# A hybrid attention and state-space layer on eight cores: rotary product, order of the first tiles, and split decay sums changed together

### What is the reference?

```python
hn = rms_norm(h, norm_mix_pre)
q_c, kv_c, k_pe, z, xbc, dt_raw = split_cols(hn @ w_in, IN_SPLITS)
# attention: q = rms_norm(q_c) @ w_uq, q_pe rotated; kv = rms_norm(kv_c) @ w_ukv, k_pe rotated
s = einsum(q_nope, k_nope) + einsum(q_pe, k_pe)        # causal softmax, then times v
# rotation: [x1*cos - x2*sin, x1*sin + x2*cos], x1 and x2 the halves of 64 channels
# state space: dt = softplus(dt_raw + bias), A = -exp(A_log)
Acs = cumsum(dt * A)
decay_in = exp(where(causal, Acs[l] - Acs[s], -inf))
y = einsum(C B^T * decay_in, xs*dt) + einsum(C, state) * exp(Acs) + D * xs
h = h + rms_norm(concat(rms_norm(attn), ssm) @ w_out)
h = h + rms_norm(conv_ffn(rms_norm(h)))
```

### Which lines change?

- `vec` and the weights `kd` and `kv0` are issued by ScalarE; x comes in five transfers (tiles 0, 1, 2-3, 4-5, 6-7).
- ScalarE makes all eight upper parts of x and only then the squares; VectorE lowers x and adds the squares after.
- `kd` and `kv0` go through x together; `kv1` takes banks 4 and 5, the sum of squares moves into it, and the swap waits for kv0's copy.
- Rotation of q: two matmuls of 64 columns with the same weight, to both halves of the partitions; one product with cos and sin; the swapped rows of k go to the other 64 partitions (one more matmul pair and one copy), and the score product adds both over 128 rows.
- The sums of dt go in between rotary and nope.
- dt*A of the window is split into upper and lower, and the segment and sum products are fp32r, two each.
- `B0` comes before the first scores, `B1` before the second; B0's and xs0's, xs1's weights are split earlier on ScalarE and VectorE.

```diff
-            sp.dma_start(vec[:, :], vectors).then_inc(s_vec, 16)
-            sp.dma_start(x32[:, 0, :], x_t[:, 0, :]).then_inc(s_x[0], 16)
-            load(0)
-            for k in range(1, KD):
-                sp.dma_start(x32[:, k, :], x_t[:, k, :]).then_inc(s_x[k], 16)
-            load(1)
+            for k0, k1 in X_PARTS:
+                sp.dma_start(x32[:, k0:k1, :], x_t[:, k0:k1, :]).then_inc(s_x[k0], 16)
...
+            sc.dma_start(vec[:, :], vectors).then_inc(s_vec, 16)
+            for i in range(2):
+                sc.dma_start(block_of(STREAM[i][0]), weights[STREAM[i][0]]).then_inc(s_land[slot_at(i)], 16)
...
-            upper_upto(1)
+            upper_upto(2)
+            for k in range(KD):
+                sc.activation(sqk[k][:, :], x32[:, k, :], ACT.Square).then_inc(s_sq, 1)
...
+            act.wait_ge(s_kpesw, 1)
+            sc.activation(two(kpe_t[ROPE:P, :]), ps[ROPE:P, 2:4, 0:HALF], ACT.Copy, scale=-1.0).then_inc(s_kpe2, 1)
...
+            upper_upto(SPLIT_AT["B0"])
             sc.preload_act_table(ACT.Tanh)
...
+            upper_upto(SPLIT_AT["xs0"])
             act.wait_ge(*used("z7"))
...
+            upper_upto(SPLIT_AT["xs1"])
...
-            for dst, r in ((qpe, slice(0, ROPE)), (qpetmp, slice(ROPE, P))):
...
+            ve.tensor_tensor(qpe[:, :].rearrange("p (a h q) -> p a h q", a=2, q=WIN),
+                             pair(2).rearrange("p a (h q) -> p a h q", q=WIN),
+                             rope_w[:, :].unsqueeze(1).unsqueeze(1).broadcast_to([P, 2, HEADS // 2, WIN]), ALU.mult)\
+                .then_inc(s_qpe, 1)
...
-            tile("kd", follow_x=True)
+            part_of_tile("kd", range(0, 3))
+            part_of_tile("kv0", range(0, 3))
+            for k in range(3, KD):
+                part_of_tile("kd", range(k, k + 1))
+                part_of_tile("kv0", range(k, k + 1))
+            part_of_tile("kv1", range(0, 3))
             pe.wait_ge(s_ones, 2)
             pe.wait_ge(s_sqadd, KD - 1)
...
+            part_of_tile("kv1", range(3, KD))
...
+            pe.wait_ge(s_evac, TILE["kv0"] + 1)
...
-                            mm(ps[0:ROPE, 4 + h // 4, cols], w[:, w0:w0 + ROPE], q_c[:, k, :], start=first, stop=last)
-                            mm(ps[ROPE:ROPE + q, 4 + h // 4, cols], w[:, w0 + q:w0 + ROPE], q_c[:, k, :], start=first, stop=last)
-                            ins = mm(ps[ROPE + q:P, 4 + h // 4, cols], w[:, w0:w0 + q], q_c[:, k, :], start=first, stop=last)
+                            for half in range(2):
+                                ins = mm(ps[half * H:(half + 1) * H, 4 + h // 4, h % 4 * WIN:(h % 4 + 1) * WIN],
+                                         w[:, h * ROPE:(h + 1) * ROPE], q_c[:, k, :], start=k == 0 and h % 4 == 0,
+                                         stop=k == KQ - 1 and h % 4 == 3)
...
+                    if chunk == KQ:
+                        dt_sums()
+                        pe.wait_ge(s_kpe2, 1)
...
-                    ins = mm(ps[:, 6 + b, 0:4 * WIN], ones[0:WIN, :], acs_mov[:, h:h + 4, :], start=True, stop=True)
+                    mm(ps[:, 6 + b, 0:4 * WIN], ones_r[:, :], acs_hi[:, h:h + 4, :], start=True, stop=False)
+                    ins = mm(ps[:, 6 + b, 0:4 * WIN], ones_r[:, :], acs_lo[:, h:h + 4, :], start=False, stop=True)
...
+            tile("B0")
             pe.wait_ge(s_kvlo, 1)
             pe.wait_ge(s_qllo, KKV)
-            pe.wait_ge(s_amov, 1)
             scores(0)
-            tile("B0")
+            tile("B1")
```

More of the change, by code:

```diff
@@ L87 @@
 FFN = AT["up0"]
+X_PARTS = ((0, 1), (1, 2), (2, 4), (4, 6), (6, 8))
+X_PART = [k0 for k0, k1 in X_PARTS for _ in range(k0, k1)]
 def slot_at(i):
@@ L353, in layer @@
         WHOLE = ((0, HALF), (HALF, TOK))
-        TILES = [("kd", 80, 0), ("kv0", P, 2), ("kv1", P, 0), ("B0", P, 6), ("B1", P, 6)] + \
+        TILES = [("kd", 80, 0), ("kv0", P, 2), ("kv1", P, 4), ("B0", P, 0), ("B1", P, 6)] + \
                 [(f"xs{m}", P, 2 - 2 * (m % 2)) for m in range(XT)]
@@ L531, in _ @@
             act.wait_ge(s_ss, 1)
-            rstd(two(rstd_b[:, :]), pair(2), 1.0 / D, s_rstd)
-            upper_upto(2)
+            rstd(two(rstd_b[:, :]), pair(3), 1.0 / D, s_rstd)
             act.wait_ge(s_dtx, 1)
@@ L780, in _ @@
                     lower_upto(0)
[L781 to L784, removed]
-                    ve.tensor_tensor(sqsum[:, :], sqk[0][:, :] if k == 1 else sqsum[:, :], sqk[k][:, :], ALU.add)\
-                        .then_inc(s_sqadd, 1)
-            lower_upto(1)
+                if k == 2:
+                    lower_upto(1)
+            lower_upto(2)
+            for k in range(1, KD):
+                dve.wait_ge(s_sq, k + 1)
+                if k > 1:
+                    dve.wait_ge(s_sqadd, k - 1)
+                ve.tensor_tensor(sqsum[:, :], sqk[0][:, :] if k == 1 else sqsum[:, :], sqk[k][:, :], ALU.add)\
+                    .then_inc(s_sqadd, 1)
+            dve.wait_ge(s_xlo, KD)
+            step(ve.tensor_tensor(xg[:, :, :], xhi[:, :, TOK - CWIN:TOK].bitcast(F32), xlo[:, :, TOK - CWIN:TOK].bitcast(F32),
+                                  ALU.add))
             dve.wait_ge(s_rstd, 1)
@@ L981, in _ @@
             decayed(1)
+            lower_upto(SPLIT_AT["xs0"])
             dve.wait_ge(s_ztanh, 1)
@@ L1151, in turn, with part_of_tile, tile @@
                 return nc.tensor.transpose(out_ap, in_ap, ident[0:k, 0:k])
-            def tile(name, follow_x=False):
+            def part_of_tile(name, ks):
+                _, m, bank = TILES[TILE[name]]
+                hi, lo = split_ready(name)
+                for k in ks:
+                    pe.wait_ge(s_xlo, k + 1)
+                    for h, (c0, c1) in enumerate(WHOLE):
+                        out = ps[0:m, bank + h, 0:HALF]
+                        w = slice(k * m, (k + 1) * m)
+                        mm(out, hi[:, w], xhi[:, k, c0:c1], start=k == 0, stop=False)
+                        mm(out, hi[:, w], xlo[:, k, c0:c1], start=False, stop=False)
+                        ins = mm(out, lo[:, w], xhi[:, k, c0:c1], start=False, stop=k == KD - 1)
+                if k == KD - 1:
+                    ins.then_inc(s_used, 1)
+            def tile(name):
                 n = TILE[name]
@@ L1223, in _, with dt_sums @@
             pe.wait_ge(s_kpe, 1)
+            for h, (c0, c1) in enumerate(WHOLE):
+                ins = mm(ps[ROPE:P, 2 + h, 0:HALF], swap[:, :], kpe_t[0:ROPE, c0:c1], start=True, stop=True)
+            ins.then_inc(s_kpesw, 1)
+            def dt_sums():
+                pe.wait_ge(s_dtm, 1)
+                pe.wait_ge(s_gpost, 1)
+                for t in range(PAST):
+                    out = ps[:, 7, t * SH:(t + 1) * SH]
+                    for u in range(t, PAST):
+                        mm(out, (after if u == t else ones)[:, :], dtm[:, 1, u, :], start=u == t, stop=u == PAST - 1)
+                mm(ps[0:WIN, 7, PAST * SH:KEYT * SH], upto[:, :], smt[0:WIN, PAST, 32:48], start=True, stop=True)\
+                    .then_inc(s_suf, 1)
             chunk = 0
@@ L1239, in _ @@
                     chunk += 1
+                    if chunk == KQ:
+                        dt_sums()
+                        pe.wait_ge(s_kpe2, 1)
                 ins.then_inc(s_used, 1)
-            pe.wait_ge(s_dtm, 1)
-            pe.wait_ge(s_gpost, 1)
-            for t in range(PAST):
-                out = ps[:, 7, t * SH:(t + 1) * SH]
-                for u in range(t, PAST):
-                    mm(out, (after if u == t else ones)[:, :], dtm[:, 1, u, :], start=u == t, stop=u == PAST - 1)
-            mm(ps[0:WIN, 7, PAST * SH:KEYT * SH], upto[:, :], smt[0:WIN, PAST, 32:48], start=True, stop=True)\
-                .then_inc(s_suf, 1)
             pe.wait_ge(s_kvt, KKV)
```

103 lines of the change are left out of this document (48 added, 55 removed).

### What does the profiler show before the change?

How to read it: one execution, slowest core, us unless ns; L and a number is a source line. 1 busy time by engine, 2 the same in 40 slices (tenths; PEclk the granted TensorE clock), 3 DMA queues, 4 the chain that set the end, 5 groups by cost and what they waited for, 6 DMA issues and landing times.

```text
span 327.0 us, 8655 instructions; the slowest of 8 cores (314.5 to 327.0 us)
## 1 busy us (share of the span) xinstructions
PE 278.0 (85%) x3877; PEld 239.4 (73%) x3877; DVE 160.7 (49%) x352; ACT 79.1 (24%) x161; POOL 6.7 (2%) x26
## 2 busy tenths in 40 slices
PE   0889999499999999789999899996688977888772
PEld 0679868379976599689999899886686756766640
DVE  3876323443686403256988867120317333344443
ACT  3843300800233303325222012210222100010022
POOL 7000000000000000000000000000000000000000
PEclk9999999958996569979999999998769979999995
DMA  7995725701040049096320253999939999999801
GB/s 169 320 290 207 250 75 161 273 20 56 15 167 24 0 142 364 26 360 271 116 79 0 72 187 132 328 318 340 384 132 323 309 323 341 341 333 329 335 2 32
DMA packets 19038, 64.96 MB, mean 199 GB/s; under 512 B 2288, under 2 KB 2424, under 8 KB 19002
## 3 DMA queue, kind: packets, MB, share of 16 engines
q1 hardware_dynamic: 19002, 64.42, 58.6%
HBM read 64.15 MB, written 0.26 MB: 197 GB/s over the span
## 4 chain that ended last, share of the span: by engine, by line
PE 79%; DVE 8%; issue 7%; DMA 2%; ACT 2%; SPq 1%; DVEq 0%; ACTq 0%
PE ps L1525 14%; PE ps L1180 10%; PE ps L1164 8%; PE ps L1165 8%; PE ps L1166 8%; PE ps L1504 6%; PE ps L1151 4%; DMA x<-x_t_d 2%; PE ps L1411 2%; PE ps L1234 2%; PE ps L1284 2%; PE ps L1493 2%; PE ps L1235 2%; PE ps L1311 1%; PE ps L1373 1%
## 5 line engine op out<-in xcount | busy, mean ns | idle before, releaser
L1164 PE MATMUL ps<-x_hi,weights_hi 128*128 128x264 f32 (+1 forms) x208 | 63.6, 306 | 14.1 <-DVE weights_lo L750 11.7
L1165 PE MATMUL ps<-x_lo,weights_hi 128*128 128x264 f32 (+1 forms) x208 | 61.8, 297 | 0.0
L1166 PE MATMUL ps<-x_hi,weights_lo 128*128 128x264 f32 (+1 forms) x208 | 61.7, 297 | 0.0
L1525 PEld LDWEIGHTS ps<-x_t,block 128*64 128x64 f32 x1408 | 47.4, 145 | 17.6 <-issue 16.4
L1525 PE MATMUL ps<-x_t,block 128*64 128x66 f32 x1408 | 48.6, 230 | 12.2 <-issue 11.2
L1164 PEld LDWEIGHTS ps<-x_hi,weights_hi 128*128 128x128 f32 (+1 forms) x208 | 41.0, 197 | 16.5 <-DVE weights_lo L750 8.3
L1165 PEld LDWEIGHTS ps<-x_lo,weights_hi 128*128 128x128 f32 (+1 forms) x208 | 41.2, 198 | 0.1
L1166 PEld LDWEIGHTS ps<-x_hi,weights_lo 128*128 128x128 f32 (+1 forms) x208 | 41.0, 197 | 0.0
L1102 DVE TENSOR_SCALAR ffn_conv<-ps,halved_gate_taps 128x64 f32<-128x64 f32 x22 | 6.6, 340 | 38.4 <-PE ps L1525 38.4
L1504 PE MATMUL ps<-block,act 128*64 128x512 f32 x88 | 23.3, 642 | 2.0 <-DVE act L1118 2.0
L901 DVE SCALAR_TENSOR_TENSOR conv<-xpad,halved_taps,conv 128x528 f32<-128x528 f32 x30 | 23.1, 769 | 1.1
(11 more groups left out here) (240 smaller groups left out, 417.1 us busy)
## 6 DMA issues: line engine op xcount, KB each, us to landing
block<-w_up_d SPq DMA_DIRECT2D x44, 512.0 KB, 10.6
block<-w_dn_d SPq DMA_DIRECT2D x22, 512.0 KB, 11.6
block<-w_out_d SPq DMA_DIRECT2D x16, 512.0 KB, 9.5
block<-w_z_d SPq DMA_DIRECT2D x8, 512.0 KB, 4.6
block<-w_xs_d SPq DMA_DIRECT2D x8, 512.0 KB, 5.7
x<-x_t_d SPq DMA_DIRECT2D x8, 264.0 KB, 7.5
block<-w_uq_d SPq DMA_DIRECT2D x4, 512.0 KB, 12.9
block<-w_q_d SPq DMA_DIRECT2D x4, 384.0 KB, 11.0
```

Of the source, the lines that this page charges most:

```text
L1164: mm(out, hi[:, w], xhi[:, k, c0:c1], start=k == 0, stop=False)
L1165: mm(out, hi[:, w], xlo[:, k, c0:c1], start=False, stop=False)
L1166: ins = mm(out, lo[:, w], xhi[:, k, c0:c1], start=False, stop=k == KD - 1)
L1525: ins = mm(ps[half * H:(half + 1) * H, (6, 2)[t // 2] + c % 2, t % 2 * WIN:(t % 2 + 1) * WIN], w[:, w0:w0 + H], x2t[:, k, :], start=k == 0 ...
```

### What were the times without the change?

| | us |
|---|---|
| median of 2 runs (328.36 and 331.36) | 329.86 |
| profiled execution, own time | 328.74 |
| its span on the slowest core (core 0) | 327.0 |
| spans of the other cores | 314.5 to 324.0 |
| TensorE matmul busy in the span | 278.0 (85%) |
| weight loads of TensorE | 239.4 (73%) |
| VectorE busy | 160.7 (49%) |
| ScalarE busy | 79.1 (24%) |

### Faster or slower?

The kernel now needs 5.7% less time.

| | kernel before | changed kernel |
|---|---|---|
| median (lowest to highest) | 329.78 us (328.13 to 333.1), 10 runs | 311.03 us (309.72 to 327.19), 11 runs |
| ratio to before | | 0.9431, 95% interval 0.9385 to 0.9477 |
| profiled execution, its span (slowest core) | 328.74, 327.0 | 311.25, 309.4 (core 3) |

The forecast was 309.3 us (302 to 319), faster. The time is 1.7 us above the number. The steps behind it held less well than the sum, as the rest shows.

A forecast was written before the change was run, and what follows sets the result against it. The kernel was taken as one long TensorE queue, losing time to waits, 1.2 GHz and badly formed instructions. Terms 2.0 + 8.0 + 3.2 + 2.3 + 0.5 + 3.4 = 19.4 took 328.74 to 309.3 us, range 302 to 319.

The forecast's parts named there:

- Start, 2.0 us: From the beginning to `q`: kv0's work fills kd's waits, `q` starts sooner; gain 2.0 us, range 1 to 3.
- Rotary, net 8.0: Rotary part of `uq`: 12.05 us becomes 3.0, gain 9.1, less 1.1 for the swapped rows; net 8.0 us.
- `B0` ahead of the scores, 3.2: Between `uk` and the first scores: B0 fills TensorE's wait of 3.31 us; gain 3.2 us, bounds 2.5 and 3.3.
- minus 1.9: Before the masked segments: TensorE waits 2.6 us for C1 where it waited 0.77 before; a loss of 1.9 us.
- Clock, 2.3 of 4.3: At the scores and B0: half of 4.3 us lost to the low clock comes back, 2.3 us, bounds 0 and 4.3.
- Rival 3: Clock not returned or another fall, which the 2.6 us at C1 could start: 313 to 318 us; chance 0.18.
- Segments and sums: Decay products as fp32r pairs: gains 0.8 and 1.2 us, less C1's wait; net 0.5, bounds minus 1.5 and plus 2.
- `xs0` and `xs1`, 3.4: Behind `uv`: early splitting removes the wait of 3.68 us before `xs0`; gain 3.4 us, bounds 2 and 3.6.
- rival 6: ScalarE held by `xs0` and `xs1`, its o_lat copies behind the landing of xs1: slower, more than 336 us; chance 0.02.
- The end, unchanged within 2 us: Sign: distance from the last `xs7` matmul to the end unchanged within 2 us; the prediction is wrong if it grows.
- Rival 5: From 205 on the weight stream is bound by memory, not opened by `xs7`: 319 to 326 us; chance 0.10.

The follow-up runs named there:

- Run 6: Changed kernel with `kd` second in SyncE's queue, and squares and their sum ahead of `kv1`: 311.96 us, ratio 0.9537.
- run 9: Changed kernel with the sums of dt behind the nope part again: 313.36 us, beside a kernel before of 334.01.
- Run 1: Changed kernel with the rotation of q as before, three matmuls for each head and k: 321.67 us, ratio 0.9798.
- Run 3: Changed kernel with `B0` behind the first scores again and `B1` behind the second: 310.95 us, ratio 0.9484.
- run 5: Changed kernel with `B1` convolved on VectorE before row block 1's maximum: 309.88 us, ratio 0.9406.
- run 8: Changed kernel with segments and sums of the decay in f32 again, one acs product: 313.24 us, ratio 0.9577.
- run 4: Changed kernel with `xs0` and `xs1` split only behind `uv`: 317.24 us, ratio 0.9681.
- run 10: Changed kernel with half of the bytes for the MLP's weights from the fifteenth block on, so its output differs: 299.98 us.

### Why the number held, and which steps did not

- **Start, 2.0 us: mis-sized.** It gave 1.0 in the median, 0.2 between the profiled cores, and 0.5 against the middle of nine traces, all at or below the low end of its range of 1 to 3. What showed first is that `kd` lost 2.1 us. By the rule of the Trainium skill (DMA: Bandwidth & Descriptors, "Issuing engines are not separate DMA queues") that issuers share the 16 engines, the gain was to be 1. The trace agrees with the rule: `kd`, issued by ScalarE beside x, was there at 8.4 for 6.3. TensorE did not begin at 8.0, as the step had it, but at 10.1. The root was ready at 29.5 and not by 27.5: TensorE came to the sum at 26.8, and the squares, behind a landing of `kv1` that I had left out, were summed at 26.7, so neither alone was the delay. Run 6 shows that the first matmul alone moves nothing: the earlier ones ran at 1.2 GHz.
- **Rotary, net 8.0: right in its matmuls.** 3.0 us for 96 records, and 1.1 for the swap. `q` to `uk` fell from 26.2 us (core 0 of before) to 18.3 in core 0, 7.9; but in core 1, which falls at 46, to 19.9. The median gain is 6.6. The nope part behind the moved sums has 1.6 us more in the profiled core, where the clock falls, and run 9, without the sums there, has neither the fall nor the 1.6 us. The Trainium skill (TensorEngine Tiling (Array Packing), "Key Properties") would have the two changes of tiling drain TensorE, for which I had said 0.4 us. The trace shows no such time: in core 0 the sums take 2.5 us and the nope part 3.02, both as before. Run 1 shows the whole part at 9.4 to `uk` and 3.7% of the time.
- **`B0` ahead of the scores, 3.2: the wait did go, the gain did not come.** Run 3, without the new order, is as fast. I had priced the removal of one wait and the making of another in two terms, 3.2 and minus 1.9, as though the second were small; it was 2.32 and 1.13 us, 3.45 for the 2.6 forecast and 0.77 before, and a fall of the clock follows it in all cores.
- **Clock, 2.3 of 4.3: all of it came back at the scores, and not for my reason.** Scores and `B0` take 8.8 us there (2.74 and 6.06) for 13.8. It is whole in run 3 too, with a wait, so what decides there is not settled. The piece from `uk` to the segments gained 6.7: the wait of 3.3 and the clock's 5.0, less 2.7 for C1, make 5.6, and 1.1 I can't assign. Two new falls, at 46 and from 82 to 96 on, took some of it again; the falls of before between 100 and 145 are gone, which the sum had nothing for. (Rival 3 said that only core 0 has the long one there; core 3 has 17.1 us of it.) Rival 3 named C1 as the place, with 4 to 9 us; run 5 puts wait and fall together at 3.8 us at `xs7`: 2.1 at the segments, where the wait was, and 1.7 behind them.
- **Segments and sums: right in the matmuls.** 2.0 forecast, 1.7 to 2.2 measured (run 8). The net of 0.5 was added up loosely: 0.8, 1.2 and two waits of 0.33 less 1.9 make 0.8. The 1.9 was too small, as said above.
- **`xs0` and `xs1`, 3.4: right in its wait, short in what follows.** The wait of 3.7 us is gone; run 4 puts the piece at 5.8 us at `xs7`, with a fall of the clock behind the wait that I had not charged. (Six of the eight cores of before had one there, of 3.4 or 6.8 us.) The part of `xs` took 58.6 us before and 56.6 now. Of rival 6 (ScalarE held) nothing is seen.
- **The end, unchanged within 2 us: wrong.** It grew by 2.9 us in the median, by 5.4 between the profiled cores. I named that as what would make the prediction wrong, and this step of it is: the waits in the last stretch are no fixed sum behind `xs7`. Rival 5 (the weights take it back) holds for this part alone, and not because weights come late: what grew are the issue waits (18.5 us for 15.8 in the median over the cores), which run 10 ties to full DMA engines. It is no accident of one execution. In every run with all the bytes the last stretch is longer than before's 128.7 us (130.0 to 136.2, some with cores at a lower granted clock there), least in run 1, whose `xs7` ends latest, most in the ones whose `xs7` ends earliest (134.2 to 136.2 for 168.7 to 169.3). So part of what is gained ahead of it is given back in it. Why stays open; it wasn't tried.

The number held by luck as much as by its steps, since errors of both signs cancelled: start 1.0 and rotary 1.4 short, C1's waits 0.8 longer, the end 2.9 worse, against 2.4 more for `xs0` (5.8 for 3.4) and a clock at the scores that gave 5.0 for 2.3.

### What carries over to other kernels?

Charge a wait of 2 to 4 us on TensorE with more than its length: look at the clock in the records right behind it, since at `xs7` a wait of 3.7 us was worth 5.8, and one of 2.3 us was worth 3.8. Before moving a tile ahead to fill a hole, find the engine that will be late next and whether it stands idle earlier; here one moved convolution was worth 3.8 us at `xs7`, and the reordering nothing that the time shows. Where the DMA engines are full later on, gains made ahead of that stretch count in full only once a run shows the end moving with them.

### What did the runs show of the hardware?

- The sums of dt, 22 small records in 2.5 us with TensorE busy throughout and no wait ahead of them, were followed by 1.2 GHz in some cores and not in others: at 46 in four of eight in the changed kernel and in one to five in the ten other traces with the sums there and the new rotary part, and in run 1 in seven, from 52 to 57 on. Moved (run 9), they left no fall at 46.
- The same number of matmuls in the MLP ran 14 us shorter when only the bytes of transfers that nothing waited for were halved (run 10).
- With `kd` issued by ScalarE beside x on SyncE's queue, it was there at 8.4 us for 6.3; issued by SyncE behind x's first tile, at 6.5. That moved the first matmul by 2.4 us and `q` by nothing; the matmuls before 18.2 us ran at 1.2 GHz, for 14.7 in the changed kernel (run 6).
